# A transformer layer on eight cores: an affine step, a decay product, and q's squares and scaling change engines

**Profiler page.** One profiled execution on the slowest core, in us unless ns is written; L12 is line 12 of the kernel. 1 busy time (PEld: TensorE's weight loads), 2 busy tenths in 40 slices (PEclk: granted clock), 3 DMA queues, 4 the chain that ended last, 5 costly groups with the idle time before them and its releaser, 6 DMA issues.

```text
span 4655.4 us, 60732 instructions; the slowest of 8 cores (4644.6 to 4655.4 us)
## 1 busy us (share of the span) xinstructions
PE 3834.3 (82%) x20172; PEld 1821.4 (39%) x20172; DVE 1962.6 (42%) x3206; ACT 1300.2 (28%) x1999; POOL 1054.1 (23%) x964
## 2 busy tenths in 40 slices
PE   0007989798988979798999999993698898998999
PEld 0003444444444444344444444441243343443444
DVE  2003354655556465555433434332334334334332
ACT  1101323233332333333333333322322222223221
POOL 1011142424325252433311122102201101110110
PEclk9999999999999999999999999996699999999999
DMA  9997556564655556454554444442245445444435
GB/s 244 173 130 162 180 151 174 155 162 151 163 166 133 185 131 185 141 159 144 159 163 157 164 149 145 153 160 65 78 143 186 134 134 185 136 153 159 156 113 167
DMA packets 420208, 715.70 MB, mean 154 GB/s; under 512 B 124576, under 2 KB 223008, under 8 KB 419904
## 3 DMA queue, kind: packets, MB, share of 16 engines
q1 hardware_dynamic: 288000, 602.64, 41.2%
q0 software_dynamic: 101808, 42.83, 8.6%
q10 hardware_dynamic: 30096, 66.34, 4.6%
HBM read 687.69 MB, written 104.25 MB: 170 GB/s over the span
## 4 chain that ended last, share of the span: by engine, by line
PE 70%; issue 9%; DVE 9%; ACT 4%; POOL 3%; DMA 3%; another core or an unknown queue 1%; DVEq 0%; ACTq 0%; SPq 0%; POOLq 0%
PE ps L503 20%; PE ps L508 18%; PE ps L519 14%; PE ps L311 4%; PE ps L320 3%; PE ps L458 2%; DVE u L775 2%; PE ps L337 2%; POOL nt L1043 1%; PE ps L290 1%; PE ps L437 1%; DMA SZ<-sz 1%; DVE qf L812 1%; PE ps L439 1%; PE ps L304 1%
## 5 line engine op out<-in xcount | busy, mean ns | idle before, releaser
L503 PE MATMUL ps<-u,wgs 128*128 128x512 bf16 x4224 | 1039.2, 391 | 74.6 <-DVE u L775 62.9
L508 PE MATMUL ps<-u,wus 128*128 128x512 bf16 x4224 | 1013.3, 383 | 0.0
L519 PE MATMUL ps<-h,wds 128*128 128x512 bf16 x4224 | 993.6, 391 | 1.3 <-DMA wds<-wdb 1.2
L1020 DVE SCALAR_TENSOR_TENSOR th<-th,ps 128x512 f32<-128x512 f32 x528 | 362.5, 687 | 988.8 <-ACT th L751 985.1
L503 PEld LDWEIGHTS ps<-u,wgs 128*128 128x128 bf16 x4224 | 415.8, 100 | 568.5 <-issue 132.0
L1043 POOL TENSOR_TENSOR nt<-xa,rstd 128x512 f32<-128x512 f32 x320 | 435.0, 1378 | 887.6 <-ACT rstd L542 794.7
L508 PEld LDWEIGHTS ps<-u,wus 128*128 128x128 bf16 x4224 | 418.6, 99 | 517.6 <-issue 34.7
L519 PEld LDWEIGHTS ps<-h,wds 128*128 128x128 bf16 x4224 | 418.6, 100 | 499.8 <-issue 56.2
L751 ACT ACTIVATE th<-ps 128x512 f32<-128x512 f32 x528 | 314.0, 597 | 761.3 <-PE ps L503 753.0
L1022 DVE TENSOR_TENSOR h<-ps,th 128x512 bf16<-128x512 f32 x528 | 365.2, 692 | 153.2 <-PE ps L508 131.1
L1029 DVE SCALAR_TENSOR_TENSOR xa<-ps,Gm,xa 128x512 f32<-128x512 f32 x192 | 143.7, 748 | 401.3 <-PE ps L519 399.3
(11 more groups left out here) (229 smaller groups left out, 3599.4 us busy)
## 6 DMA issues: line engine op xcount, KB each, us to landing
wgs<-wgb SPq DMA_DIRECT2D x264, 512.0 KB, 4.5
wus<-wub SPq DMA_DIRECT2D x264, 512.0 KB, 5.8
wds<-wdb SPq DMA_DIRECT2D x384, 352.0 KB, 3.4
wr<-winb ACTq DMA_DIRECT2D x89, 512.0 KB, 4.1
wab<-w_ada SPq DMA_DIRECT2D x9, 4096.0 KB, 34.1
xa<-xT SPq DMA_DIRECT2D x64, 512.0 KB, 6.9
DG<-DGD ACTq DMA_DIRECT2D x120, 160.0 KB, 4.0
X<-xa SPq DMA_DIRECT2D x32, 512.0 KB, 7.7
```

Of the source, the lines that this page charges most:

```text
L503: m = e.matmul(ps[b][:, 0:512], wg[w % 2][:, kc, j * 128:(j + 1) * 128], u1[:, kc, :], start=kc == 0, stop=kc == KC - 1)
L508: m = e.matmul(ps[b + 1][:, 0:512], wu[w % 2][:, kc, j * 128:(j + 1) * 128], u1[:, kc, :], start=kc == 0, stop=kc == KC - 1)
L519: o = e.matmul(ps[m % 4][:, 0:512], wd[w % 3][:, f, :], h1[:, 11 * k + f, :], start=k + f == 0, stop=k == 1 and f == 10)
L1020: e.scalar_tensor_tensor(out=th[f % 2], in0=th[f % 2], scalar=1.0, in1=ps[b][:, 0:512], op0=ALU.add, op1=ALU.mult).then_inc(*s_sg.tick((i, ...
```

**Old kernel.**

| what | value |
|---|---|
| time, median of 3 runs | 4654.79 us (4651.92 to 4663.09) |
| profiled execution | 4657.06 us, span of its slowest core 4655.4 us |
| TensorE busy | 3834.3 us, 82% |
| VectorE busy | 1962.6 us, 42% |
| ScalarE busy | 1300.2 us, 28% |
| GpSimd busy | 1054.1 us, 23% |
| chain that ended last | TensorE 70%, issue 9%, VectorE 9%, ScalarE 4%, GpSimd 3% |
| affine step (L775), whole span | 320 pieces, 243.2 us, mean 800 ns |

**Task.**

```python
def _ada_norm(h, gain, shift, scale):
    return _rms(h) * gain * (1.0 + scale) + shift
...
    lmat = jnp.exp(jnp.where(mask, seg, -jnp.inf))
    cb = jnp.einsum('bclgn,bcsgn->bgcls', cc, bc)
    y_diag = jnp.einsum('bgcls,bgrcls,bcsgrp->bclgrp', cb, lmat, xdt)
...
    y = y_fwd + y_bwd + xs * d_skip...      # both directions of the scan
    q = _partial_rope(_rms(q) * q_norm_w, positions)
...
        h = h + 0.5 * (1.0 + g1) * _swiglu(_ada_norm(h, ...ffn1), ...)
        h = h + (1.0 + g2) * _token_mix(_ada_norm(h, ...mix), ...)
        h = h + 0.5 * (1.0 + g3) * _swiglu(_ada_norm(h, ...ffn2), ...)
```

**Modification.** The affine step of all three norms (`scale`, VectorE's tensor_scalar) becomes `affine`, ScalarE's Identity with scale and bias, in the slots that `scale` had. The product of E with the backward mask becomes `decay_b`, on GpSimd, both halves of a chunk in one slot ahead of the weighted copies; the y matmuls, the next exp into E and the next chunk's mask tables wait for both products (a new signal, `s_mb`). q's squares are taken by ScalarE straight from PSUM into the buffer of the convolution's tanh, and q times its reciprocal root moves to GpSimd behind that root (a new signal, `s_qn`).

```diff
...
         xpre = T("xpre", [8, 642], BF16); xe = T("xe", [6, 260], BF16); xc = T("xc", [8, 512], BF16)
-        ct = T("ct", [512]); cv = T("cv", [512])
+        ct = T("ct", [512]); qsq = ct; cv = T("cv", [512])
         dt0 = T("dt0", [4, 16]); dt1 = T("dt1", [4, 16]); dt2 = T("dt2", [4, 16]); dt3 = T("dt3", [4, 16]); cst = T("cst", [2, 64])
...
                 m.then_inc(*s_yo.tick(c)); freed[b] = s_yp.at(c)
-                b = bank(("y", c)); q.wait_ge(*s_xd.at(c)); q.wait_ge(*s_m.at((c, 1)))
+                b = bank(("y", c)); q.wait_ge(*s_xd.at(c)); q.wait_ge(*s_m.at((c, 1))); q.wait_ge(*s_mb.at((c, 1)))
                 e.matmul(ps[b][:, 0:512], ident, xD, start=True, stop=False)
...
         def act_program(q):
             e = q.e
-            e_free = []
+            e_free = []; e_free_b = []
             def square(i, k, sq, xs_, signal):
...
                 e.activation(out=rstd, in_=rstd, func=AF.Exp, scale=-0.5).then_inc(*signal.tick(i))
+
+            def affine(kind, i, which, u, kcs):
+                for kc in kcs:
+                    n = nth[kind, i, kc]
+                    q.wait_ge(*s_nt.at((kind, i, kc)))
+                    e.activation(out=u[:, kc, :], in_=nt[n % 2], func=AF.Identity, scale=Am[:, which * 8 + kc:which * 8 + kc + 1], bias=Bm(which, kc)).then_inc(*s_un.tick((kind, i, kc)))
             def kv_out(i, k):
...
             def z_tanh(i, k):
...
                 if e_free: q.wait_ge(*e_free[-1])
+                if e_free_b: q.wait_ge(*e_free_b[-1])
                 e.activation(out=E, in_=ps[where["zq", i, 4, k]][:, 0:512], func=AF.Tanh, scale=0.5).then_inc(*s_za.tick((i, k)))
...
                 if n > 0: q.wait_ge(*s_qro.at(OQ[n - 1]))
-                e.activation(out=qf, in_=ps[where["zq", i, 6, k]][:, 0:512], func=AF.Copy).then_inc(*s_qe.tick((i, k)))
+                e.activation(out=qf, in_=ps[where["zq", i, 6, k]][:, 0:512], func=AF.Copy)
+                q.wait_ge(*s_xc.at((i, 7)))
+                e.activation(out=qsq, in_=ps[where["zq", i, 6, k]][:, 0:512], func=AF.Square).then_inc(*s_qe.tick((i, k)))
                 if k % 2: slab_done(i, 6 + k // 2)
...
             def seg_exp(c, g):
...
                 if e_free: q.wait_ge(*e_free[-1])
+                if e_free_b: q.wait_ge(*e_free_b[-1])
                 e.activation(out=E, in_=ps[where["seg", c, g]][:, 0:512], func=AF.Exp).then_inc(*s_ex.tick((c, g)))
-                e_free.append(s_m.at((c, g)))
+                e_free.append(s_m.at((c, g))); e_free_b.append(s_mb.at((c, g)))
             def hf_copy(c):
...
                     if s == 1: root("B", i, s_ssB, s_rsB)
+                    if 2 <= s < 6:
+                        if s == 2 and i > 0: q.wait_ge(*(s_q.at((i - 1, 3)) if is_own(i - 1) else s_xp.at((i - 1, nblk(i - 1) - 1))))
+                        affine("B", i, 1, u2, (2 * s - 4, 2 * s - 3))
                     if s == 5:
...
                     if s == 32: root("A", i, s_ssA, s_rsA)
+                    if 33 <= s < 37: affine("A", i, 2, u1, (2 * s - 66, 2 * s - 65))
                     yield
...
             q.wait_ge(*s_pre.at(0))
-            q.wait_ge(*s_xl[0].at((0, 3))); squareA(0, 0); squareA(0, 1); root("A", 0, s_ssA, s_rsA)
+            q.wait_ge(*s_xl[0].at((0, 3))); squareA(0, 0); squareA(0, 1); root("A", 0, s_ssA, s_rsA); affine("A", 0, 0, u1, range(8))
             q.wait_ge(*s_cw.at(7)); q.wait_ge(*s_dgo.at(0))
...
                     if i + 1 < NT1 and m == 3: root("A", i + 1, s_ssA, s_rsA)
+                    if i + 1 < NT1 and m >= 4:
+                        if m == 4: q.wait_ge(*s_u.at((i, FC - 1)))
+                        affine("A", i + 1, 0, u1, (2 * m - 8, 2 * m - 7))
                     if i < NT1 and m == 5:
...
             def step(i):
                 i.then_inc(*q.own()); q.sync()
-
-            def scale(kind, i, which, u, kcs):
-                for kc in kcs:
-                    n = nth[kind, i, kc]
-                    q.wait_ge(*s_nt.at((kind, i, kc)))
-                    e.tensor_scalar(out=u[:, kc, :], in0=nt[n % 2], scalar1=Am[:, which * 8 + kc:which * 8 + kc + 1], scalar2=Bm(which, kc), op0=ALU.mult, op1=ALU.add).then_inc(*s_un.tick((kind, i, kc)))
             def dt_neg(i):
...
             def rms(src, ss, signal, key):
-                step(e.tensor_tensor(out=scrd, in0=src, in1=src, op=ALU.mult))
-                step(e.tensor_reduce(out=ss, in_=heads(scrd), axis=AX.X, op=ALU.add))
+                if src is kf: step(e.tensor_tensor(out=scrd, in0=src, in1=src, op=ALU.mult))
+                step(e.tensor_reduce(out=ss, in_=heads(scrd if src is kf else qsq), axis=AX.X, op=ALU.add))
                 e.tensor_scalar(out=ss, in0=ss, scalar1=1.0 / 64, scalar2=EPS, op0=ALU.mult, op1=ALU.add).then_inc(*signal.tick(key))
             def rope(src, ss, w, outb, rstd_ready, key, cosv, sinv, split, free, done):
                 s3 = heads(src); o3 = heads(outb)
-                q.wait_ge(*rstd_ready.at(key))
-                step(e.tensor_tensor(out=s3, in0=s3, in1=bc(ss, 2, 64), op=ALU.mult))
+                if src is kf:
+                    q.wait_ge(*rstd_ready.at(key))
+                    step(e.tensor_tensor(out=s3, in0=s3, in1=bc(ss, 2, 64), op=ALU.mult))
+                else: q.wait_ge(*s_qn.at(key))
                 if free is not None: q.wait_ge(*free)
...
             def cb_mask(c):
...
                 q.wait_ge(*s_cb.at(c))
-                if c > 0: q.wait_ge(*s_m.at((c - 1, 1)))
+                if c > 0: q.wait_ge(*s_m.at((c - 1, 1))); q.wait_ge(*s_mb.at((c - 1, 1)))
                 e.tensor_tensor(out=CBf, in0=p2, in1=bc(MKF, 1, 2), op=ALU.mult)
...
                 E3 = E.rearrange("p (r l) -> p r l", l=128)
-                e.tensor_tensor(out=Mf[g], in0=E3, in1=bc(CBf[:, g, :], 1, 4), op=ALU.mult)
-                e.tensor_tensor(out=Mb[g], in0=E3, in1=bc(CBb[:, g, :], 1, 4), op=ALU.mult).then_inc(*s_m.tick((c, g)))
+                e.tensor_tensor(out=Mf[g], in0=E3, in1=bc(CBf[:, g, :], 1, 4), op=ALU.mult).then_inc(*s_m.tick((c, g)))
             def y_sum(c):
...
             def pre(i):
...
                 for s in range(38):
-                    if 2 <= s < 6:
-                        if s == 2 and i > 0: q.wait_ge(*(s_q.at((i - 1, 3)) if is_own(i - 1) else s_xp.at((i - 1, nblk(i - 1) - 1))))
-                        scale("B", i, 1, u2, (2 * s - 4, 2 * s - 3))
                     if s == 6: dt_neg(i)
...
                     if 26 <= s < 30: resid(i, 2 * s - 52); resid(i, 2 * s - 51)
-                    if 33 <= s < 37: scale("A", i, 2, u1, (2 * s - 66, 2 * s - 65))
                     yield
...
             step(e.memset(hf, 0.0)); step(e.memset(hfb, 0.0))
-            scale("A", 0, 0, u1, range(8))
             for i in IT:
...
                 for m in range(8):
-                    if i + 1 < NT1:
-                        if m >= 4: scale("A", i + 1, 0, u1, (2 * m - 8, 2 * m - 7))
                     next(side, None)
...
+
+            def decay_b(c, g):
+                q.wait_ge(*s_cbm.at(c)); q.wait_ge(*s_ex.at((c, g)))
+                if c > 0: q.wait_ge(*s_y.at(c - 1))
+                e.tensor_tensor(out=Mb[g], in0=E.rearrange("p (r l) -> p r l", l=128), in1=bc(CBb[:, g, :], 1, 4), op=ALU.mult).then_inc(*s_mb.tick((c, g)))
             def weighted(c):
...
                     if s == 9 + nblk(i): edge(i)
-                    if is_own(i) and s - 1 in q_at: head_rstd(qss, s_qv, (i, q_at[s - 1]), s_qr)
+                    if is_own(i) and s - 1 in q_at:
+                        k = q_at[s - 1]; head_rstd(qss, s_qv, (i, k), s_qr)
+                        q.wait_ge(*s_qr.at((i, k)))
+                        e.tensor_tensor(out=heads(qf), in0=heads(qf), in1=bc(qss, 2, 64), op=ALU.mult).then_inc(*s_qn.tick((i, k)))
                     for n, (c, j) in enumerate(chunks(i)):
...
                         if s == b - 1 and c < NH: q.wait_ge(*s_tab.at(i)); decay_in(c)
-                        if s == b + 1: q.wait_ge(*s_tab.at(i)); weighted(c)
+                        if s == b + 1:
+                            q.wait_ge(*s_tab.at(i))
+                            if c < NH: decay_b(c, 0); decay_b(c, 1)
+                            weighted(c)
                     yield
...
```

More of the change, by code:

```diff
@@ L241, in build @@
         s_z = sig("z_mm", OQ); s_za = sig("z_tanh", OQ); s_sz = sig("sz", OQ); s_szo = dsig("sz_out", OQ)
-        s_q = sig("q_mm", OQ); s_qe = sig("q_out", OQ); s_qv = sig("q_var", OQ); s_qr = sig("q_rstd", OQ); s_qro = sig("q_rope", OQ); s_qt = sig("q_tr", OQ); s_qtb = sig("qT", OQ); s_qto = dsig("qt_out", OQ)
+        s_q = sig("q_mm", OQ); s_qe = sig("q_out", OQ); s_qv = sig("q_var", OQ); s_qr = sig("q_rstd", OQ); s_qn = sig("q_by_rstd", OQ); s_qro = sig("q_rope", OQ); s_qt = sig("q_tr", OQ); s_qtb = sig("qT", OQ); s_qto = dsig("qt_out", OQ)
```

(2 more changed lines are left out.)

**Outcome.** Slower: a run takes 0.62% more time than it did.

The kernel takes 4685.6 us (4685.64 and 4685.21 us, against 4651.92 to 4663.09 us before): 1.0062 of the time before, interval 1.0038 to 1.0086. Two more runs, in which one die was at a granted clock of 0.83 to 0.86 against 0.95 on the other, are left out. So it is slower by 0.6%, where 4603 us was forecast. The profiled execution took 4685.64 us.

A forecast was written before the change was run, and what follows sets the result against it. TensorE was taken to set the pace in the eight tiles beside FFN 1, held up by VectorE; winning back a third of 157.1 us of waits, 50 to 55 us, with about nothing elsewhere, gave 4603 us, 4545 to 4670 in eight of ten cases.

The forecast's parts named there:

- TensorE is the pace in the owned tiles and is held up by VectorE coming late: Eight tiles beside FFN 1: TensorE busy 424.83 of 500 us, its waits ending on VectorE's queue sum to 157.1 us.
- About 27 us a tile, near 215 us over eight, leave VectorE: Eight tiles beside FFN 1: affine steps, backward products, squares and scalings leave VectorE, about 27 us a tile, near 215 us.
- ScalarE takes 0.6 us a piece and has the room: Work moved to ScalarE in those tiles: about 0.6 us a piece, with ScalarE busy 158.25 of 500 us.
- The far tiles and the last FFN give about nothing: Outside the eight tiles: TensorE and GpSimd's normalising product set the pace, so the gain is about nothing.
- A part of the 63.3 us wait stays under another name, and a third of the waits on VectorE is won back: Chain to the y matmuls: GpSimd's products and copies keep part of that wait; 50 to 55 us are won back.
- The way to the other side, GpSimd making y late with its copies behind the products, 24 chunks times 3 us: Slower case: GpSimd and ScalarE, held by affine steps, make y later than VectorE did; about 4725 us, slower 0.16.
- Two rivals: Experiments' other explanations of the loss: ScalarE held up by the affine step; the extra handover of q's scaling. No chances given.

**Why the prediction was wrong.**

The forecast was 4603 us, faster, for less work on VectorE; measured were 4685.6 us, 1.0062 of the time before (1.0038 to 1.0086). In the profiles the change loses 68.9 us where the owned tiles' mixer runs beside FFN 1 (1639.1 to 1708.0 us, median of the 8 cores) and wins 44.2 us behind it (2518.4 to 2474.2 us). The forecast had 50 to 55 us of gain in the first stretch and about nothing in the second.

**Main cause.** The backward decay products were put on GpSimd ahead of the chunk's weighted copies, and GpSimd works its list in order. The products wait there for ScalarE's exp, and the copies, the next normalising products and q's root and scaling all wait behind them. The copies started 10.2 us after their input was written, on average, where it had been 1.2 us. TensorE's y matmuls came to wait 86.2 us for the copies where they had waited 63.3 us for the product, and the wait on ypart, VectorE's sum behind q's rotation, went from 41.8 to 101.4 us. That this is the cause is shown from three sides. With only the product put back on VectorE the kernel takes 0.9866 of the time before (0.9844 to 0.9888), 2% less than with the whole change, and the owned tiles 83.4 us less (1624.6 us). With only the product moved, and nothing else, it takes 1.0258 (1.0228 to 1.0288). With the whole change but the copies ahead of the products it takes 0.9923 (0.9883 to 0.9963), the copies start 1.7 us after their input, and the owned tiles take 1646.7 us: the order of two calls is worth 61.3 us of the 83.4 that the product's move costs here.

Point by point:

- *TensorE is the pace in the owned tiles and is held up by VectorE coming late.* The waits were there (157.1 us on VectorE's masks, products, ypart and hf), but less work on VectorE hardly shortens them. With the product left on VectorE and the rest moved these waits still sum to 78.6 + 27.0 + 13.7 + 15.6 + 3.1 = 138.0 us, and the owned tiles gain 14.5 us, not 50 to 55. That kernel is 1.3% faster, near the 1.1% of the forecast, but by luck: 44.8 us of it lie behind the owned tiles.
- *About 27 us a tile, near 215 us over eight, leave VectorE.* Near: over the eight owned tiles its busy time on the slowest core fell by 190 us, from 906 to 716.
- *ScalarE takes 0.6 us a piece and has the room.* The size was off, an affine step takes 810 ns, but the room was there: with the affine step back on VectorE and the rest as changed the kernel takes 1.0198 of the time before.
- *The far tiles and the last FFN give about nothing.* Wrong: the stretch behind the owned tiles gave 44.2 us, 29.9 of it in the last FFN, and this is the affine step's move, since with the affine step back on VectorE it takes 2522.1 us, as before. TensorE's waits for the affine step fell from 108.7 to 65.6 us over the kernel. These 108.7 us could be read from the profile before and were not in the forecast's sum. The two misses partly cancel, so 0.6% is less than what the wrong step cost.
- *A part of the 63.3 us wait stays under another name, and a third of the waits on VectorE is won back.* This is the step that failed. GpSimd's part was priced by the duration of its products, 19 us a tile, which was near (8 at 1.54 us and 4 at 1.04 us are 16.5 us); what it cost was where they stood in its list. The wait under another name was larger than the old one, and the prediction did not follow the queue on past the copies, to q's root: VectorE had q's squares summed at 1089.98 us in the tile looked at, GpSimd came to the root at 1099.98, and VectorE idled 10.18 us with y_sum behind it. From the chunk's first exp to the end of ypart the changed kernel needs 26.5 us, the kernel before 20.3; about half of the difference is q coming later (15.4 us after the exp, 12.2 before), the other half is its rotation, which took 9.1 us beside GpSimd's work and 6.2 before.
- *The way to the other side, GpSimd making y late with its copies behind the products, 24 chunks times 3 us.* The mechanism was the one that came, and y waited 2.8 us a time (86.2 us, 31 times) for the copies. That its 70 us are near the 68.9 lost in the owned tiles is luck: the copies' wait replaced one of 63.3 us, and most of the loss is ypart's, eight waits in eight tiles. It got 0.16 for a chance, too little: that the copies would stand behind an exp they don't need could be read from the diff.

Two rivals fell. ScalarE waits 251.2 us for GpSimd ahead of affine steps, but moving them back costs another 1.4% (1.0198 / 1.0062). And q's scaling on GpSimd is no cause: back on VectorE the kernel takes 1.0119 (0.9991 to 1.0248), with a ypart wait of 95.8 us.

One expectation of ours was refuted on the way: the ypart wait is no measure of the harm. It is 78.6 us with the product back on VectorE and 100.4 with the copies first, in kernels that are faster than before, and 49.4 with the product moved alone, in the slowest. The chain from the exp to ypart is 20.3, 22.7 and 26.5 us long in these three; TensorE waits at its end for longer where it waits less on the way. What binds those chunks next is that chain: VectorE's sum of q's squares, GpSimd's root and scaling, then the rotation and y_sum in VectorE's list.

Still open: how the 22.1 us in the owned tiles between the copies-first order (1646.7 us) and the product on VectorE (1624.6 us) split between GpSimd's slower product and the rest of its queue; why sz, VectorE's gate on z, is now waited for (2.9 us before, 18.9 after, 22.5 with the product back); and what moving q's scaling is worth by itself. With it back on VectorE the owned tiles take 1721.8 us against 1708.0, which points to a gain of some 14 us that the times don't show.

**What to carry to other kernels.**

Before an operation is moved to an idle engine, write down what stands behind it in that engine's list and whether its input comes later than theirs: an engine at 23% busy over the kernel (36% in the owned tiles) can still be the one that is late. If it has to go there, put it behind everything that is ready earlier. Split the time by stages before a change is judged: here a net loss of 0.6% held a gain of 44 us and a loss of 69. A wait that moves from one row to another is judged by the length of the chain that it ends, from a common event, and not by the size of the row.

**What the runs showed of the hardware.**

An affine step on ScalarE took 810 ns, where an exp from SBUF to SBUF without columns for bias or scale (the root's second half, 128x512 float32) took 629. From PSUM, tanh without a bias column took 597 ns and the Ln of the root, with one, 687. My estimate from these four is some 90 ns for each per-partition column, bias or scale.

VectorE's small steps of q's rotation (128x64) took 0.22 to 0.23 us with GpSimd idle, in the kernel before at 1084.86 to 1085.5 us. With GpSimd's products running beside them they took 0.88 to 1.07 us, in the same rotation at 1081.89 to 1084.75 us, and 0.88 to 1.30 us in the changed kernel at 1105.80 to 1112.1 us; the rotation of one q took 9.1 us there. The Trainium skill (SBUF — State Buffer, "Who interferes with whom") says that a VectorE tensor_tensor with both inputs in SBUF contends with GpSimd's reads, and that the one that comes second is blocked for the whole of the other's instruction; that agrees, since each of the first four small steps there ended 0.08 to 0.09 us after the end of one of GpSimd's 1.03 to 1.1 us instructions. The sum over the kernel did not grow by as much: the six small steps of all q's rotations took 88.9 us where they had taken 68.9, but the rotations' two wide steps fell from 57.8 to 51.4 us and the decay of the scan's states (scrd) from 55.7 to 42.3.
